# ScalarE's function-table loads written by hand, in a two-layer diffusion backbone

### What does this kernel compute?

```python
def _rms_norm(x, g):
    return x * lax.rsqrt(jnp.mean(x * x, axis=-1, keepdims=True) + NORM_EPS) * g

def _conv_module(h, pw1_w, pw1_b, dw_w, dw_b, ln_g, ln_b, pw2_w, pw2_b):
    a = h @ pw1_w + pw1_b
    half = a.shape[-1] // 2
    a = a[..., :half] * jax.nn.sigmoid(a[..., half:])
    a = _depthwise_conv(a, dw_w) + dw_b
    a = jax.nn.silu(_layer_norm(a, ln_g, ln_b))
    return a @ pw2_w + pw2_b

def _moe(h, router_w, router_b, w_gate, w_up, w_down):
    scores = jax.nn.sigmoid(h @ router_w)
    sel = scores + router_b          # best group of 4 experts, then its best two
    ...
    for e in range(N_EXPERTS):
        a = jax.nn.silu(h @ w_gate[e]) * (h @ w_up[e])
        out = out + gates[:, e:e + 1] * (a @ w_down[e])
    return out

for i in range(2):
    m = jnp.split(silu(c) @ ada_w[i] + ada_b[i], 6)      # for context with silu(c_ctx)
    x = x + m[2] * mixer[i](_modulate(_rms_norm(x, norm_mix_g[i]), m[0], m[1]))
    x = x + m[5] * _moe(_modulate(_rms_norm(x, norm_ffn_g[i]), m[3], m[4]), ...)
return _rms_norm(x, final_norm_g)
```

### Which lines change?

Added calls load a table set by hand. Each stands where the program comes to the need for another set, ahead of the wait of the activation that uses it: the logarithm's in `take_factor` ahead of all its waits, the exponential's right behind the logarithm, the sigmoid's at the beginning of `experts` and of the gates, the set of SiLU behind the row copies, behind the layer norm's factor and at the start, and two for the norm of the attention heads. With them the compiler puts in no loads of its own. Activations, their operands, their waits and their order are those of before.

```diff
--- before.py
+++ after.py
@@ -1003,6 +1003,11 @@
             rows(rowsB[B_SUB:B_SUB + 1, :], a["diff_subln_g"], 1)
             rows(tap_rows[0:TAPS, :], a["conv_dw_w"][0], 1)
 
+            def table(name):
+                act.preload_act_table_set(name)
+
+            LN, EXP, SIGMOID, SILU = "natural_log", "exp_and_others", "sigmoid_and_others", "silu_and_others"
+            table(SILU)
             act.wait_ge(vec_c, 1)
             act.activation(sc[:, :, QW - 2], colA[:, A_CC:A_CC + KC], ACT.Silu).then_inc(c_silu, 1)
             act.activation(sc[:, :, QW - 1], colA[:, A_C:A_C + KC], ACT.Silu).then_inc(c_silu, 1)
@@ -1017,12 +1022,14 @@
                     act.activation(Vt[:, k, c0:NTOK], X[:, k, c0:NTOK], ACT.Square).then_inc(n_sq, 1)
 
             def take_factor(name, bank, c0):
+                table(LN)
                 if name == "ln":
                     act.wait_ge(ada_t, 2)
                     act.wait_ge(var_p, 1)
                 else:
                     act.wait_ge(n_ms, NORM[name] + 1)
                 act.activation(R[:, c0:NTOK], ps[:, bank, c0:NTOK], ACT.Ln, bias=epsc[:, 0:1]).then_inc(n_log, 1)
+                table(EXP)
                 act.wait_ge(n_log, FACTORS[name])
                 act.activation(R[:, c0:NTOK], R[:, c0:NTOK], ACT.Exp, scale=-0.5).then_inc(n_inv, 1)
 
@@ -1039,6 +1046,7 @@
             def experts(l):
                 m = moes[l]
                 T, NH = TL[l], TM[l] // MH
+                table(SIGMOID)
                 act.wait_ge(m.route_p, 1)
                 act.copy(R[:, T0[l] * P:NTOK], ps[:, 3, T0[l] * P:NTOK]).then_inc(m.route_c, 1)
                 for g in range(2 * T):
```

### Where does the old version spend its time?

The page is one execution under the profiler, slowest core; times in us unless marked ns, Lnnn a source line. Parts: engine busy times, 40 slices in busy tenths (PEclk is TensorE's granted clock), DMA queues, the critical chain, the costliest instruction groups (busy, mean ns, idle before and its releaser), DMA issues.

```text
span 1268.7 us, 11292 instructions
## 1 busy us (share of the span) xinstructions
PE 1042.4 (82%) x4176; PEld 481.7 (38%) x4176; DVE 386.5 (30%) x832; ACT 270.9 (21%) x483; POOL 150.2 (12%) x143
## 2 busy tenths in 40 slices
PE   5799969997369999989835999997683988788863
PEld 3244426333224343333313646444562333333323
DVE  2199995101611122112015213337314111110102
ACT  3305454414400000000005202124431000000003
POOL 1007790000200110100120000000001000000010
PEclk9899989999679999999876999999895998899886
DMA  9975553974359999999459112111035899999932
GB/s 321 388 259 214 183 194 140 339 270 201 157 196 366 383 382 404 419 411 425 205 205 348 69 66 75 59 66 67 1 133 223 331 400 402 397 403 402 406 151 98
DMA packets 65582, 322.19 MB, mean 254 GB/s; under 512 B 4234, under 2 KB 4579, under 8 KB 53234
## 3 DMA queue, kind: packets, MB, share of 16 engines
q1 hardware_dynamic: 57760, 296.76, 60.1%
q0 software_dynamic: 7120, 23.54, 4.9%
q10 hardware_dynamic: 642, 1.08, 0.3%
HBM read 303.27 MB, written 18.09 MB: 253 GB/s over the span
## 4 chain that ended last, share of the span: by engine, by line
PE 50%; issue 21%; DMA 9%; DVE 8%; POOL 5%; ACT 4%; SPq 1%; POOLq 0%; DVEq 0%; PEldq 0%; ACTq 0%
PE ps L699 12%; PE ps L910 6%; PE ps L713 6%; DVE ps L1550 5%; PE ps L882 5%; PE ps L906 4%; PE ps L613 4%; POOL V L531 3%; DMA UB<-token_rows 3%; PE ps L967 2%; DMA ring<-in_ada_w 2%; PE ps L626 2%; PE ps L643 2%; DMA H<-in_moe_w_up 2%; PE ps L947 1%
## 5 line engine op out<-in xcount | busy, mean ns | idle before, releaser
L699 PE MATMUL ps<-ring,UB 128*64 128x512 f32 x976 | 243.8, 604 | 7.6 <-DVE V L1442 3.1
L699 PEld LDWEIGHTS ps<-ring,UB 128*64 128x64 f32 x976 | 83.4, 139 | 151.7 <-issue 144.0
L1435 DVE COPY V<-ps 128x512 f32<-128x512 f32 (+1 forms) x32 | 17.9, 558 | 349.7 <-PE ps L613 349.7
L713 PE MATMUL ps<-ring,V 128*64 128x512 f32 x480 | 119.7, 649 | 1.4 <-issue 0.8
L1550 DVE SCALAR_TENSOR_TENSOR ps<-UB,cw,ps 128x512 f32<-128x512 f32 (+1 forms) x174 | 118.8, 709 | 4.0
L613 PE MATMUL ps<-cst,UB 128*128 128x128 f32 x320 | 53.2, 314 | 77.6 <-DMA UB<-token_rows 71.5
L848 PE MATMUL ps<-H,ring 128*128 128x512 f32 x256 | 114.7, 607 | 2.6 <-ACT H L1035 2.6
L557 POOL DMA_INDIRECT expert_rows<-V,wrow x39 | 38.1, 977 | 520.1 <-ACT V L1069 380.1
L1058 ACT ACTIVATE V<-ps 64x512 f32<-64x512 f32 x39 | 23.0, 591 | 332.4 <-PE ps L699 332.4
L910 PE MATMUL ps<-H,ring 128*128 128x256 f32 (+1 forms) x256 | 88.8, 500 | 6.4 <-ACT H L1035 5.4
L531 POOL TENSOR_TENSOR V<-V,zrow 128x512 f32<-128x512 f32 x60 | 76.3, 1271 | 106.9 <-ACT zrow L1117 98.6
(11 more groups left out here) (223 smaller groups left out, 1027.8 us busy)
## 6 DMA issues: line engine op xcount, KB each, us to landing
ring<-in_moe_w_gate SPq DMA_DIRECT2D x26, 2048.0 KB, 18.8
ring<-in_moe_w_up SPq DMA_DIRECT2D x24, 2048.0 KB, 17.6
ring<-in_moe_w_down SPq DMA_DIRECT2D x24, 2048.0 KB, 18.4
ring<-in_ada_w SPq DMA_DIRECT2D x19, 2048.0 KB, 16.5
ring<-in_conv_pw_w SPq DMA_DIRECT2D x6, 2048.0 KB, 19.0
ring<-in_diff_w_qkv SPq DMA_DIRECT2D x6, 2048.0 KB, 15.0
W<-in_ada_w SPq DMA_DIRECT2D x5, 2048.0 KB, 8.0
H<-in_moe_w_gate SPq DMA_DIRECT2D x4, 2048.0 KB, 11.4
```

What stands on the lines that cost most here:

```text
L699: mm = pe.matmul(dst, hT[:, b, k * P + h * MH:k * P + (h + 1) * MH], w[:, k, :], start=(k == 0), stop=(k == KC - 1))
L713: mm = pe.matmul(down_out(h)[c * MH:(c + 1) * MH, :], eaT[:, k * P + h * MH:k * P + (h + 1) * MH], down[:, k, c * 512:(c + 1) * 512], star ...
```

### What were the times without the change?

| what | value |
| --- | --- |
| time, median of 3 runs | 1276.1 us (1273.73 to 1279.82) |
| the profiled execution's own time | 1270.19 us |
| its span in the trace | 1268.7 us |
| TensorE busy | 1042.4 us (82%) |
| VectorE busy | 386.5 us (30%) |
| ScalarE busy | 270.9 us (21%), 483 instructions |
| GpSimd busy | 150.2 us (12%) |
| chain that ended last | TensorE 50%, issue 21%, DMA 9%, VectorE 8%, GpSimd 5%, ScalarE 4% |

### What was expected?

TensorE and the expert weights' transfers were taken to bound most of the kernel, short TensorE-ScalarE-VectorE chains the places changed. Three loads at 1.28 us sum to 3.8 us: 1276.1 - 3.8 = 1272.3 us, range 1268.5 to 1277 us.

### What happened to the run time?

New time over old: 0.9934, so faster.

| what | before | after |
| --- | --- | --- |
| time, median of 22 runs each, taken side by side | 1274.85 us (1270.63 to 1283.81) | 1266.51 us (1260.56 to 1276.88) |
| ratio | | 0.9934, 95% interval 0.9919 to 0.995 |
| the profiled execution's own time, its span | 1270.19 us, 1268.7 us | 1268.14 us, 1266.6 us |

The kernel became 0.66% faster: 8.4 us, by the interval 6.4 to 10.3 us. The prediction had 3.8 us and 1272.3 us with a range that ended at 1268.5 us.

A forecast was written before the change was run, and what follows sets the result against it.

The forecast's parts named there:

- the sum: Whole kernel: three loads taken off the chain, 3 x 1.28 = 3.8 us or 0.3%, from 1276.1 to 1272.3 us.
- which loads count: Whole kernel: only loads that started late and lie on the chain gain, three of them, 1.28 us each.
- the convolution's layer norm: Its logarithm's load at 225.35 us started late on the chain; moved earlier, it gains 1.28 us.
- the sigmoid of each expert stage: Loads behind two row copies, at 326.62 and 953.36 us; they run during ScalarE's router wait, 1.28 us each.
- the exponentials': Six loads following the logarithm with 0.1 us of idle time together; nothing to hide them in, so no gain.
- the four logarithms' that already ran early: Four of six logarithm loads already ran ahead of their wait, so no gain was counted.
- two late ones under a transfer and under TensorE's products: First norm's logarithm (24.73 us) under modulation weights' transfer, first gate's sigmoid (58.99 us) under TensorE's products; both worth nothing.
- the loads' own price: Each load costs 1.28 us as before too; taking one off the chain gains that much.
- Pushing the second layer's router copy back: Second expert stage: the early sigmoid load may push the router's copy by 0.1 us, which delays nothing on the chain.
- that a shift of 1.28 us is worth 1.28 us: At the layer norm and both expert stages: each load moved earlier by 1.28 us saves 1.28 us, 3.8 us together.
- The range: Whole kernel's time: 1268.5 to 1277 us about a forecast of 1272.3 us; runs of before scatter by 6 us.

### Why was the prediction wrong?

The kernel was expected to gain 3.8 us, and it gained 8.4 us (interval 6.4 to 10.3 us). The whole gain comes from three table loads that now run ahead of their waits: with these put back the kernel took as long as before. The loads' own time is about half of it, 4.15 us. The step that failed concerns the rest, 4.2 us by subtraction: the sum had no term for TensorE's products behind these waits, which in the traces became 3.86 us shorter as well, at a higher granted clock. How much of this is left over the whole kernel is less sure than the loads' part.

**Right: which loads count.** Of 21 loads only those were counted that started late and ended a wait on the chain: the convolution's layer norm and the sigmoid of each expert stage. With these three alone put back behind their waits, the other loads still written by hand and ahead, the kernel took 1274.71 us against 1274.09 us of the kernel before (ratio 1.0007, 0.9982 to 1.0032). Within that interval they are the whole cause. The loads that were left out of the sum (the exponentials', the four logarithms' that already ran early, and two late ones under a transfer and under TensorE's products) brought nothing that can be measured.

**Right to 0.2 us: the loads' own price.** A load takes 1.283 us by hand as it did automatically. Taking it off the chain gave 1.28 us at the layer norm, and 1.42 and 1.45 us up to the scatter in the expert stages. In layer two, 0.1 us of that is overlap: the sigmoid starts while the copy ahead of it still ends, which a load doesn't. Not all of the rest above 1.28 us need be the loads': with only the layer norm's load moved, both stretches were already 0.3 us shorter. Pushing the second layer's router copy back, by 0.17 us, cost nothing, since its row copy started as long behind the norm as before (9.04 us). Together the three give 1.28 + 1.42 + 1.45 = 4.15 us.

**Wrong: that a shift of 1.28 us is worth 1.28 us.** The sum took the work behind each wait to last as long as before. In the traces the products behind each of the three waits got shorter too, as more of them ran at 2.4 GHz instead of 1.2 GHz:

- Behind the layer norm TensorE's idle time fell from 2.71 to 1.43 us. In all four traces that have the late load and that idle time, the granted clock fell to 1.2 GHz as the 16 products began (0.03 us ahead to 0.53 us behind the first), and they took 8.71 to 8.73 us; in the three with the early load they kept 2.4 GHz and took 7.03 or 7.04 us. With the load as late as before, but TensorE kept busy with products that nobody reads, they took 7.03 us as well. That is 1.70 us, shown to come from the idle time.
- The first expert's products start after 20 and 14 us of idle time, at 1.2 GHz. With the sigmoid ahead the clock rose 3.6 instead of 5.8 us behind the first product in layer one, and 2.0 instead of 4.1 us in layer two. Two microseconds at half the clock are 1.0 us of work, and the stretches were 1.1 and 1.0 us shorter. Why the clock rose sooner, behind idle time that was as long as before (19.66 and 19.78 us, 13.70 and 13.67 us), stays open.

These 1.70 + 1.11 + 1.05 = 3.86 us beside the loads' 4.15 us make 8.0 us in the six stretches, and the timed runs have 8.4 us.

**What is shown of the clock's part, and what isn't.** That the products follow the granted clock and not the load is shown. That the clock must give 3.86 us for these three loads isn't. In a kernel with the load as late as before, products that nobody reads saved the layer norm's 1.7 us, but in its trace they came back as a fall of the clock 65 us later (the next norm's products took 8.83 instead of 7.13 us), and no gain of that kernel could be measured (ratio 0.9987, 0.9964 to 1.001). With the early load it came back there in one trace of three. With TensorE kept busy ahead of the first expert, the early sigmoid's 1.0 us turned into a loss of 1.0 and 1.4 us. And attention was 2.1 us longer in the profiled execution after than in that of before, with TensorE busy for 245.6 instead of 243.3 us at a mean granted clock of 0.91 instead of 0.92, though a kernel with late loads had this as well. So what a shorter wait gains from the clock in one place can be lost in another, and that the six stretches' 8.0 us come so near the timed 8.4 us is in part chance.

In the timed runs, what is left beside the loads is 8.4 - 4.15 = 4.2 us, by the interval 2.2 to 6.2 us. The runs' granted clocks give a second estimate: the mean was 0.9117 over 35 runs of the kernel before and 0.9135 over the 22 of the kernel after, which weren't taken side by side. With the two levels that makes 225 and 219 us at the lower one, and 5.8 us less at half the clock are worth at most 2.9 us. The loads and this part are then up to 7.0 us, inside the gain's interval. How the clock's part is divided over the rest of the kernel stays open, as the profiled executions differ by 5.8 to 7.5 us in the experts that wait for weights. With the logarithm alone ahead the kernel gained 2.8 us (ratio 0.9978, 0.9952 to 1.0003), with the sigmoids alone 2.7 us (0.9979, 0.9956 to 1.0001); both intervals are too wide to tell the loads from loads and clock. Together these make 5.5 us where all three ahead made 8.4 us, a difference that the intervals allow and no run explains.

**The range** was drawn from the scatter of three runs about a sum without this term; its lower end lay 3.8 us below the forecast, and the time came 5.8 us below it: 4.6 us from a gain larger than forecast, and 1.2 us because the kernel before itself measured 1274.85 us instead of the 1276.1 us of its first three runs.

### What carries over to other kernels?

A table load that stands behind a wait is found by the idle time ahead of it: price it only where that wait ends on the chain, and move it ahead of all waits of its activation. Then look at what waits behind it: if it is TensorE, read the granted clock of its next products, because an idle time that is shorter by a microsecond can spare a stretch at half the clock, in the three stretches here almost as much again as the loads. Book that part as uncertain, since it can come back at a later short wait, as it did here in one trace of three.

### What did the runs show of the hardware?

A load costs 1283 ns and nothing behind it: before, the layer norm's load ran from 225.35 to 226.63 us and its logarithm started at 226.65 us. The Trainium skill ("ScalarE: Activation LUTs", "What ACT_TABLE_LOAD costs") has about 1283 ns for the load and about 1380 ns for a drain, 2.66 us a switch. The 1283 ns agree with this case's trace; a drain of that length is not seen in it, and taking a load off the chain gave 1.28 to 1.45 us, so the measurement decides for the smaller figure here.

Some of the clock's falls and rises came at nearly the same places of the kernel in each trace: with the late load it fell 0.49, 0.53, 0.45 and -0.03 us behind the first of the 16 products, and the first expert took 19.67, 19.72 and 19.71 us in three executions. There a shift of one microsecond had the same effect in each trace. Not everywhere: at the norm of the first expert stage two executions with the same program up to that place took 71.75 and 73.45 us. The Trainium skill ("TensorE: Matmul & The Clock Gate", "Part 1: The HAM clock gate") says that the number of products at the lower clock varies from run to run of one kernel; the second pair agrees, and the first two sets of numbers show stretches where it hardly did. Whole runs of one kernel differ in the granted clock as well: of the 35 runs of the kernel before, the shortest, 1265.71 us, had a mean of 0.919, and the longest, 1279.97 us, 0.908.
